# Weights and tokens of the mixers in the first two blocks as two rounded parts, three products each

**Profiler page.** How to read it: one execution, slowest core, us unless ns; L and a number is a source line. 1 busy time by engine, 2 the same in 40 slices (tenths; PEclk the granted TensorE clock), 3 DMA queues, 4 the chain that set the end, 5 groups by cost and what they waited for, 6 DMA issues and landing times.

```text
span 1994.2 us, 25758 instructions
## 1 busy us (share of the span) xinstructions
PE 1898.9 (95%) x10906; PEld 1624.8 (81%) x10906; DVE 1021.7 (51%) x1512; ACT 819.0 (41%) x1250; POOL 216.7 (11%) x207
## 2 busy tenths in 40 slices
PE   6999999999899999999999999889999999888998
PEld 5888888897688888888888889677888888757887
DVE  4676464142556556656455223446665342455654
ACT  5555422141455445544432133246545244225442
POOL 0000015231000000000001432100000021120000
PEclk9999999999999999999999999999999999699999
DMA  9554543411436554655353421335565442015561
GB/s 321 183 190 127 180 131 102 127 43 64 149 113 195 189 190 158 214 187 190 117 161 113 120 85 44 115 117 172 184 188 186 124 149 85 1 54 200 190 190 64
DMA packets 210811, 284.79 MB, mean 143 GB/s; under 512 B 7896, under 2 KB 186249, under 8 KB 210569
## 3 DMA queue, kind: packets, MB, share of 16 engines
q1 hardware_dynamic: 210697, 283.15, 44.5%
HBM read 282.09 MB, written 1.05 MB: 142 GB/s over the span
## 4 chain that ended last, share of the span: by engine, by line
PE 80%; DVE 6%; issue 4%; ACT 3%; POOL 3%; DMA 2%; SPq 1%; POOLq 0%; DVEq 0%; ACTq 0%
PE psum L873 18%; PE psum L1311 9%; PE psum L875 8%; PE psum L457 7%; PE psum L459 7%; PE psum L458 7%; PE psum L1337 6%; PE psum L1246 2%; PE psum L1262 2%; PE psum L1346 2%; PE psum L1325 2%; DVE weights_lo L409 2%; PE psum L872 1%; PE psum L541 1%; PE psum L1251 1%
## 5 line engine op out<-in xcount | busy, mean ns | idle before, releaser
L873 PE MATMUL psum<-x_hi_lo,weights_hi 128*128 128x512 f32 x1504 | 525.2, 398 | 2.6 <-DVE arena L993 2.6
L409 DVE TENSOR_TENSOR weights_lo<-weight_ring,weights_hi 128x2048 fp32r<-128x2048 f32 x180 | 406.7, 2290 | 138.2 <-ACT weights_hi L402 138.0
L875 PE MATMUL psum<-x_hi_lo,weights_lo 128*128 128x256 f32 x1316 | 369.3, 281 | 0.0
L402 ACT CAST weights_hi<-weight_ring 128x2048 fp32r<-128x2048 f32 x180 | 337.0, 1907 | 22.5 <-DVE xnT L1918 10.3
L873 PEld LDWEIGHTS psum<-x_hi_lo,weights_hi 128*128 128x128 f32 x1504 | 273.7, 188 | 56.0 <-DVE weights_lo L409 3.0
L875 PEld LDWEIGHTS psum<-x_hi_lo,weights_lo 128*128 128x128 f32 x1316 | 248.7, 189 | 7.6
L879 ACT COPY arena<-psum 128x256 f32<-128x256 f32 x188 | 69.3, 372 | 296.7 <-PE psum L873 296.1
L457 PE MATMUL psum<-weights_hi,h_hi_lo 128*128 128x512 f32 x480 | 187.7, 391 | 1.1 <-DVE h_hi_lo L2759 1.1
L459 PE MATMUL psum<-weights_hi,h_hi_lo 128*128 128x512 f32 x480 | 186.9, 389 | 0.0
L458 PE MATMUL psum<-weights_lo,h_hi_lo 128*128 128x512 f32 x480 | 186.8, 389 | 0.0
L1311 PE MATMUL psum<-xnT,weight_ring 128*128 128x256 f32 x768 | 170.3, 382 | 2.4 <-ACT arena L1690 2.4
(11 more groups left out here) (440 smaller groups left out, 2804.9 us busy)
## 6 DMA issues: line engine op xcount, KB each, us to landing
weight_ring<-in_ffn_gate SPq DMA_DIRECT2D x44, 1024.0 KB, 5.5
weight_ring<-in_ffn_up SPq DMA_DIRECT2D x44, 1024.0 KB, 5.4
weight_ring<-in_ffn_down SPq DMA_DIRECT2D x44, 1024.0 KB, 4.9
weight_ring<-in_w_in SPq DMA_DIRECT2D x44, 1024.0 KB, 5.8
weight_ring<-in_mlp_w SPq DMA_DIRECT2D x32, 1024.0 KB, 5.5
weight_ring<-in_w_out SPq DMA_DIRECT2D x12, 1024.0 KB, 4.9
weight_ring<-in_xattn_k SPq DMA_DIRECT2D x8, 1024.0 KB, 5.3
weight_ring<-in_xattn_v SPq DMA_DIRECT2D x8, 1024.0 KB, 5.1
```

The lines of the kernel that those rows point to most:

```text
L402: e.op.copy(hi_of(key), ring_t[:, slot_of(key), :]).then_inc(hi_cut.step(key), 1)
L409: e.op.tensor_tensor(w_lo[:, slot_of(key), :], ring_t[:, slot_of(key), :], hi_of(key).bitcast(F32), SUB).then_inc(lo_cut.step(key), 1)
L873: m = T.matmul(psum[:, b, :], part(0, k), flat(x_hl[:, k]), start=k == 0, stop=k == KD - 1)
L875: T.matmul(psum[:, b, 256:512], part(1, k), x_hl[:, k, 0, :], start=False, stop=False)
```

**Timings so far.**

| what | value |
|---|---|
| time, median of 3 executions | 1998.38 us (1993.21 to 2000.84) |
| profiled execution | 1996.2 us, span 1994.2 us |
| granted TensorE clock, mean | 0.981 |
| PE busy | 1898.9 us (95%) |
| DVE busy | 1021.7 us (51%) |
| ACT busy | 819.0 us (41%) |
| POOL busy | 216.7 us (11%) |
| share of PE in the chain that ended last | 80% |

**Computes.**

```python
h = parallel_head_groups(rms_norm(x, norm_pre[l, 1]), cos, sin, w_in[l], ..., w_out[l])
x = x + rms_norm(h, norm_post[l, 1])

def parallel_head_groups(u, cos, sin, w_in, conv_w, ret_log_gamma, a_log, dt_bias, gdn_norm_w, w_out):
    proj = u @ w_in                                # 1024 x 4112
    rq, rk, rv, rg, qkv, z, a, bl = jnp.split(proj, IN_SPLITS, axis=-1)
    o_ret = retention_group(rq, rk, rv, rg, cos, sin, ret_log_gamma)
    o_gdn = gdn_group(qkv, z, a, bl, conv_w, a_log, dt_bias, gdn_norm_w)
    return jnp.concatenate([o_ret, o_gdn], axis=-1) @ w_out

def gdn_group(qkv, z, a, bl, conv_w, a_log, dt_bias, norm_w):
    qkv = jax.nn.silu(centred_depthwise_conv(qkv, conv_w))      # 5 taps
    q, k, v = heads...; q = l2n(q) * GDN_HEAD_DIM ** -0.5; k = l2n(k)
    # two directions, each a triangular solve per chunk and a scan over chunks
    ...

# of the cross attention that follows, the mixer computes beforehand:
k = (mem_n @ wk).reshape(b, m, XATTN_HEADS, XATTN_HEAD_DIM)
v = (mem_n @ wv).reshape(b, m, XATTN_HEADS, XATTN_HEAD_DIM)
```

**Modification.** In both mixers every slab of `w_in`, of the memory's keys and values and of `w_out` is cut into hi and lo, and the tokens, the normalized memory and the mixed columns are held in hi and lo; each product becomes three. The six q, k, v slabs join the common list of cuts; the first two of them are now multiplied with the tokens as the stationary operand and turned afterwards. The hi parts of the other slabs lie in buffers that are not alive then, those of the ten job slabs in ring slots (`lend`). Three lo cuts go to GpSimd, the rest to VectorE. Buffers are moved for that, the mixer's post-norm gains are loaded later, and the first level of the inverses uses a transpose in place of a product with the identity.

```diff
+    def lend(self, key, among, until):
+        s = next(n for n in self.order if n in among)
+        self.order.remove(s)
+        self.order.append(s)
+        self.of[key] = (s, 0)
+        before, self.done[s] = self.done[s], until
+        return before
...
+            for i in range(6):
+                plan_cut((("mixer", l), "qkv", i), columns(a["w_in"][l], 2048 + 256 * i))
...
-                            m = T.matmul(bv[:, h, :], LM[:, h, :], ident[0:p, 0:p], start=True, stop=True)
+                            m = T.transpose(bv[:, h, :], LM[:, h, :], ident[0:p, 0:p])
...
+        MIX_CUTS = [("ab", 0)] + MEM_JOBS + JOB_SLABS + [("w_out", k) for k in range(4)]
+        POOL_CUTS = [MEM_JOBS[n] for n in (0, 2, 4)]
+        mem_at, job_at, out_at = (lambda n: 1 + n), (lambda n: 9 + n), (lambda n: 19 + n)
...
+        def mix_cut_hi(e, r, to):
+            for n in range(e.cuts.get(r, 0), to):
+                key = MIX_CUTS[n]
+                hi = mix_hi(r, key)
+                e.wait_ge(*ring.landed((r,) + key))
+                for point in mix_hi_clear(r, key):
+                    e.wait_ge(*point)
+                e.op.copy(hi, ring_t[:, slot_of((r,) + key), 0:hi.shape[1]]).then_inc(hi_cut.step(r, *key), 1)
+            e.cuts[r] = max(to, e.cuts.get(r, 0))
+        def mix_cut_lo(e, r, to):
+            for n in range(e.cuts.get(r, 0), to):
+                key = MIX_CUTS[n]
+                if (key in POOL_CUTS) != (e.name == "POOL"):
+                    continue
+                hi, s = mix_hi(r, key), slot_of((r,) + key)
+                size = hi.shape[1]
+                e.wait_ge(*hi_cut.at(r, *key))
+                m = e.op.tensor_tensor(w_lo[:, s, 0:size], ring_t[:, s, 0:size], hi.bitcast(F32), SUB)
+                m.then_inc((lo_cut_pool if e.name == "POOL" else lo_cut).step(r, *key), 1)
+            e.cuts[r] = max(to, e.cuts.get(r, 0))
+        def split_T(e, key, w, cut_at, src, after, product, among, until_):
+            b, clear = banks.take(key, among, until_)
+            e.wait_ge(*cut_at)
+            for point in clear + after:
+                e.wait_ge(*point)
+            for j in range(2):
+                for k in range(KD):
+                    m = mm3(e.op, psum[:, b, 256 * j:256 * j + 256], [w[i][:, k, P * j:P * j + P] for i in range(2)],
+                            [src[i][:, k, :] for i in range(2)], k == 0, k == KD - 1)
+            m.then_inc(product.step(*key), 1)
+        # split_N: the same with the tokens stationary; mix_out: the same for 512 columns of w_out
...
     def mixer_sync(e, l):
+            for job in JOB_SLABS:
+                get(*job)
+                lent[r, job] = ring.lend((r, job, "hi"), range(NFIX), [product.at(r, *job)])
             for k in range(4):
                 fetch(e, (r, "w_out", k), rows(a["w_out"][l], 2 * k), out_spent(r, k))
+            e.wait_ge(*product.at(r, "wT", 1))
+            load_post(e, r, a["norm_post"][l, 1])
...
     def mixer_vector(e, l):
+            mix_cut_lo(e, r, 1)
+            cut_lo(e, until(r, 4))
             e.wait_ge(*product.at(r, "ab_turned"))
...
+            cut_lo(e, until(r, 5))
             for i in range(6):
-                e.wait_ge(*mix_moved.at(r, "raw", i))
+                e.wait_ge(*mix_moved.at(r, "raw", max(i, 1)))
...             # the convolution of slab i
+                if i == 1:
+                    cut_lo(e, until(r, 6))
                 if i == 4:
                     for t in range(NT):
-                        norm_vector(e, ("memory", l), t, memT, vec_at["mem_norm"] + 8 * l, False)
+                        norm_vector(e, ("memory", l), t, memT_f, vec_at["mem_norm"] + 8 * l, False)
+            mix_cut_lo(e, r, mem_at(2))
+            for g in range(2):
+                four = slice(4 * g, 4 * g + 4)
+                e.wait_ge(*rows_scaled.at(("memory", l), g, "hi"))
+                V.tensor_tensor(memT_part[1][:, four], memT_f[:, four], memT_part[0][:, four].bitcast(F32), SUB).then_inc(columns_made.step(("memory", l), g, "lo"), 1)
             for i in range(4):
...             # the unit lengths of slab i
+                mix_cut_lo(e, r, mem_at(4 + i))
...
+                mix_cut_lo(e, r, (mem_at(8), mem_at(8), job_at(1), job_at(2))[n])
...
-                V.tensor_copy(mixT[:, 0:4, P * t:P * t + P], per_head(bank("ret_turned", t))).then_inc(made.step(r, "ret_columns", t), 1)
+                e.wait_ge(*mix_moved.at(r, "ret_columns", t))
+                columns_lo("ret_turned", t, 0).then_inc(made.step(r, "ret_columns", t, "lo"), 1)
...
-        FOLLOWING = {("ffn1", 0): False, ("mixer", 0): True, ("cross", 0): True, ("ffn2", 0): True,
-                     ("ffn1", 1): False, ("mixer", 1): True, ("cross", 1): True, ("ffn2", 1): False,
+        FOLLOWING = {("ffn1", 0): True, ("mixer", 0): True, ("cross", 0): True, ("ffn2", 0): True,
+                     ("ffn1", 1): True, ("mixer", 1): True, ("cross", 1): True, ("ffn2", 1): False,
```

More of the change, by code:

```diff
@@ L84, in __init__ @@
     def __init__(self, name, op):
-        self.name, self.op, self.passed = name, op, {}
+        self.name, self.op, self.passed, self.cuts = name, op, {}, {}
     def wait_ge(self, sem, value):
@@ L1416, in build, with mix_hi @@
             jobs = jobs[took:]
+        JOB_SLABS = [j for point_jobs in MIX_JOBS for j in point_jobs if j[0] in ("r", "v", "g", "z")]
+        MIX_CUTS = [("ab", 0)] + MEM_JOBS + JOB_SLABS + [("w_out", k) for k in range(4)]
+        POOL_CUTS = [MEM_JOBS[n] for n in (0, 2, 4)]
+        mem_at, job_at, out_at = (lambda n: 1 + n), (lambda n: 9 + n), (lambda n: 19 + n)
+        MEM_HI = [None, HI_X, HI_L, HI_QK, None, HI_X, None, HI_X]
+        lent = {}
+        def mix_hi(r, key):
+            name, i = key
+            whole = xnT_rounded[:, :, :].rearrange("p k t -> p (k t)")
+            if name == "ab":
+                return m_ab_hi
+            if name in ("mk", "mv"):
+                h = MEM_HI[MEM_JOBS.index(key)]
+                return whole if h is None else w_hi[:, h, :]
+            if name == "w_out":
+                raw_at = 4096 + 12 * TOK
+                return (whole, arena_rounded[:, raw_at:raw_at + SLAB], arena_rounded[:, 0:SLAB], arena_rounded[:, SLAB:2 * SLAB])[i]
+            return w_lo[:, ring.of[(r, key, "hi")][0] if Signal.known else 0, :]
@@ new lines, in mix_hi_clear @@
+        def mix_hi_clear(r, key):
+            name, i = key
+            if name in ("mk", "mv"):
+                n = MEM_JOBS.index(key)
+                same = [m for m in range(n) if MEM_HI[m] == MEM_HI[n]]
+                if same:
+                    return [mix_product.at(r, *MEM_JOBS[same[-1]])]
+                if MEM_HI[n] is None:
+                    return []
+                return [mix_product.at(r, "qkv", i) for i in range(6) if cut_no[(r, "qkv", i)] % NHI == MEM_HI[n]]
+            if name == "w_out":
+                return ([inv_product.at(r, 3, "w", len(LEVELS) - 1)], [ret_product.at(r, "scores", 3)],
+                        [mix_product.at(r, "u", 3)], [mix_product.at(r, "u", 3)])[i]
+            return lent.get((r, key), [])
@@ new lines, in split_N @@
+        def split_N(e, key, w, cut_at, src, after, product, among, until_):
+            b, clear = banks.take(key, among, until_)
+            e.wait_ge(*cut_at)
+            for point in clear + after:
+                e.wait_ge(*point)
+            for t in range(NT):
+                for k in range(KD):
+                    m = mm3(e.op, psum[:, b, 256 * t:256 * t + 256], [src[i][:, k, P * t:P * t + P] for i in range(2)],
+                            [w[i][:, k, :] for i in range(2)], k == 0, k == KD - 1)
+            m.then_inc(product.step(*key), 1)
@@ new lines, in mix_out @@
+        def mix_out(e, r, k, t, between=None):
+            w = mix_parts(r, ("w_out", k))
+            e.wait_ge(*mix_lo(r, ("w_out", k)))
+            for n in range(2):
+                for j in range(2):
+                    m = mm3(e.op, psum[:, 2 * t + n, :], [x_hl[:, 2 * k + j, i, P * t:P * t + P] for i in range(2)],
+                            [w[i][:, j, half(n)] for i in range(2)], k + j == 0, k + j == 4)
+                if k == 3:
+                    m.then_inc(out_product.step(r, k, t, n), 1)
+                elif n:
+                    m.then_inc(out_product.step(r, k, t), 1)
+                if n == 0 and between:
+                    between()
@@ L1429, in mixer_sync @@
             get = lambda name, i: fetch(e, (r, name, i), mix_slab(l, (name, i)), product.at(r, name, i))
+            fetch_cuts(e, until(r, 2))
             get("ab", 0)
[L1431 to L1438, removed]
+            fetch_cuts(e, until(r, 4))
@@ L1453, in mixer_tensor @@
             all_ready = ready[0] + ready[1]
             moved = lambda *name: [mix_moved.at(r, *name)]
+            two = [banks.take((r, "rows", t), WORK4, moved("rows", t)) for t in range(NT)]
+            for t, (b, clear) in enumerate(two):
```

(102 more changed lines are left out.)

125 lines of the change are left out of this document (83 added, 42 removed).

**After the run.** The kernel now needs 2.9% more time.

The changed kernel took 2056.62 us (median of 4 executions, 2054.69 to 2058.67), 1.0293 times the time before (95% interval 1.0269 to 1.0317). It is slower by 2.9%. The profiled execution took 2056.95 us, its span is 2055.2 us.

The account below looks back on a forecast made before the run. The prediction took TensorE to set the pace in the mixers: some 34 us saved per mixer, 68 in all, of which 10 to 13 per mixer survive, about 23 together, giving 1975 us (1942 to 2003).

Parts of the forecast that it names:

- The price on TensorE: Mixers: a product of rounded parts follows after 0.12 us, three cost 0.36 against 0.43 for a plain 256-column matmul.
- The promised 68 us of relief: TensorE in both mixers: some 34 us saved per mixer, 68 in all, not all of it reaching the end.
- The step that failed first: First memory product, behind convolution and cuts: not before 269 us (was 266), TensorE idle about 13 us, q, k, v saving lost.
- The step that failed next: Unit lengths with their cuts hold the transposes behind them, so the inverses begin about as late as before.
- The job slabs: Ten slabs per mixer whose saving survives: 12 us, less 2 or 3 of waits for ring slots.
- The output projection: End of each mixer: 3 us of its saving survive, as its turned columns now pass two engines.
- The way to the other side: Lent ring slots and queued cuts: TensorE waits 2 us before each job slab, clock falls, 2010 us; slower by over 0.5%: 0.11.

**Why the prediction was wrong.**

The forecast was 1975 us, faster, with a range of 1942 to 2003; measured was 2056.62, slower. The main cause of the outcome is that splitting the memory slabs put their cuts (the subtractions that make the lo parts, with their waits for ScalarE's hi parts) on VectorE's in-order chain, ahead of the memory products, the unit lengths and the decays. With these eight slabs per mixer multiplied as plain float32 again, and all else of the change kept, the kernel took 2007.49 us; with the lo subtractions of the memory, job and output slabs left out and all products and hi cuts kept, it took 2006.97.

- The price on TensorE was right as a price: 0.12 us from one 256-column product to the next. The promised 68 us of relief became 43.8 us less busy time. Part of the gap is that products which follow a long wait run at the lower clock, 0.22 us apart: in the two mixers busy time fell from 622.2 to 579.8 us, and to 565.4 in the kernel without these subtractions and with two cuts moved later, where TensorE waits less.
- The step that failed first: "I expect that product not before 269 us, where it stood at 266", with 13 us of idle TensorE. The chain was named rightly (convolution, a cut, the memory's lo part), but it was summed with the durations of the kernel before. The first memory product came 20.0 us later in its mixer and TensorE waited 4.4 and 18.7 us around it. The forecast left out that GpSimd's lo cuts of 4.7 to 4.8 us hold up the taps of VectorE's convolution: two groups of eight took 9.18 and 7.49 us and not 3.25. With these cuts given to VectorE, the groups took 3.25 again, the product came 8.0 us earlier and the kernel took 2043.76 us. With plain memory slabs the whole 20.0 us came back.
- The Trainium skill, page "SBUF — State Buffer", section "Who interferes with whom", says that a VectorE instruction with two SBUF inputs contends with a GpSimd instruction that reads SBUF, and that the port pair they share is an exclusive lock. The trace agrees in the main: 5.9 of the 7.2 us that GpSimd ran beside the first group were added to it, 4.2 of 4.7 beside the second.
- The step that failed next: the inverses would "begin about as late as before". They began 37.7 us later in the first mixer. Of this, 16.4 us arose between the transposes behind the unit lengths and the inverses, where the forecast had charged cuts only at their own 2.29 us. There a cut also brings its wait into an in-order queue: VectorE idled 4.2 and 3.4 us in front of two cuts, for hi parts that ScalarE could make only after a later memory product. With these two cuts moved behind later decays, and nothing else, the inverses began 10.8 us earlier and the kernel took 2047.82 us. With that and the subtractions left out it took 1996.76, as the kernel before.
- The job slabs: 12 us, less 2 or 3 for waits, were to survive. From the first job slab to the last product of the inverses the time fell by 10.1 us (131.3 to 121.2), as forecast. But GpSimd's last step of the retention did not come as much earlier: the wait for it grew from 2.7 to 7.6 us and took 4.9 back. The output projection, forecast at 3 us, gave 0.6 from the turned columns to the end.
- The way to the other side was seen in outline (cuts queued behind other work, TensorE's clock falling), but put at the job slabs, at 2010 us and with a small chance. TensorE has no wait among most of the job slabs (420 to 490 us is busy throughout); it lay ahead of them.
- The fall of the mean granted clock, 0.981 to 0.952, is as large as the loss, but the runs speak for a consequence in the main: between 265 and 290 us TensorE was busy for 2.05 us and the clock's mean was 0.59. Without subtractions and with the two cuts moved later the clock was 0.964 and the time that of before.

What stays open: without subtractions and with the two cuts moved later the first memory product is still 8.9 us late, and the relief of TensorE gives no gain. The added cuts of the q, k, v slabs do not explain the 8.9 us, since they stand ahead of that product in the kernel with plain memory slabs too, where it came 1.9 us earlier than before. What that kernel leaves out besides is the memory's two parts, the hi part on ScalarE ahead of the copy that the last taps read (1.99 us) and the lo part on VectorE behind these taps (2.35 us), and ScalarE's cuts of the memory slabs; no run took one of these away alone.

**What to carry to other kernels.**

A trade that relieves TensorE and loads VectorE has to be priced on VectorE's chain, stage by stage: at 57% busy VectorE still set when the next stage could begin. In an in-order queue a helper instruction costs its own time and also its wait, so it goes behind the work that others wait for, and not in front of it with a wait for a buffer that a later product frees. Work given to GpSimd is not free for VectorE: look at what VectorE reads in that very stretch.

**What the runs showed of the hardware.**

- GpSimd took 4.61 to 4.82 us for a subtraction of 128 x 2048 float32 numbers, VectorE 2.29. The Trainium skill, page "GPSIMD Engine Reference", section "4.1 Engine selection", gives about twice the time for elementwise work on two inputs; the trace agrees.
- Not every VectorE instruction was held up. Beside GpSimd's third cut (308.69 to 313.30 us) a reciprocal of one input kept its 3.35 us, and the two-input product right behind it took 1.61 us in place of 0.69, as the timeline of VectorE in the changed kernel shows:

```profile
308.84 3.35 DVE L1997 RECIPROCAL arena<-arena 128x512 f32<-128x512 f32 x1 [0.70 <-ACT arena L1872]
312.23 1.61 DVE L1999 SCALAR_TENSOR_TENSOR arena<-arena 128x512 f32<-128x512 f32 x1
```

- The mixer of the last block, which is all but untouched, took 234.2 us in the profile of the changed kernel and 241.9 in that with two cuts moved later (235.7 before). The windows of the two show the same stretch under another granted clock (us, busy PE, PEld, DVE, ACT, POOL, clock, DMA share, GB/s). The changed kernel:

```profile
1790.00:1830.00 40.00, 35.22 (x308) 25.00 (x308) 27.24 (x70) 6.48 (x22) 12.96 (x11) 0.94 0.00 1
1830.00:1868.00 38.00, 31.44 (x128) 18.02 (x125) 18.65 (x35) 12.25 (x25) 5.03 (x6) 0.96 0.31 104
```

With the two cuts moved later, 17 us earlier:

```profile
1773.00:1813.00 40.00, 36.28 (x284) 25.85 (x282) 25.87 (x69) 4.79 (x18) 12.93 (x11) 0.84 0.00 1
1813.00:1851.00 38.00, 31.92 (x105) 18.15 (x106) 14.70 (x29) 9.04 (x17) 4.52 (x5) 0.81 0.29 97
```

The longer time also stands in the profiles of three other kernels: all cuts on VectorE, two of them later and the memory's lo part first; the slabs' lo subtractions left out; and plain memory slabs (241.9 to 242.0 us). Why the clock differs there stays open. So a difference of 8 us between two kernels need not come from the edit, and the times at which fixed points of the mixers are reached are the better measure. It adds to the times of kernels that were faster than the changed one, so it does not weaken what was read from them.
